# A streaming encoder on eight cores: products of ones in TensorE's waits, and another limit of weight slabs under way

## The edit

SyncE's limit becomes a table by slab: three under way ahead of XQ 0 (the queries to the memory), no limit from XQ 0 to FF1 15, so that there only a free buffer is waited for, and four from FF1 16 on. TensorE gets 21 products of f32 ones by ones (128 x 128 by 256 columns), whose results nobody reads, in nine places, ahead of waits: before the score's read-back, in the state-space loop at three rounds, around the injection of the states, ahead of OUT, XO and FF1, and around the norm between XO and FF1. It also waits for that norm's last add (sub_ready) between two groups of them.

```diff
@@ -56,7 +56,7 @@
 
 
 RING = 12
-UNDER_WAY = 3
+UNDER_WAY = [3 if t < SLAB["XQ", 0] else 4 if t > SLAB["FF1", 15] else None for t in range(NSLAB)]
 STAGE_BUFFERS, TOKEN_BUFFERS, SCORE_BUFFERS, GATE_BUFFERS, NORM_BUFFERS, MEMORY_BUFFERS = (
     range(12, 16), range(16, 21), range(21, 24), range(24, 27), range(27, 30), range(30, 36))
 BUFFERS = 36
@@ -351,8 +351,9 @@
             def slab(t):
                 if BEFORE[t] is not None:
                     sp.wait_ge(slab_done, BEFORE[t] + 1)
-                if t >= RING:
-                    sp.wait_ge(w_loaded[SLOT[t - UNDER_WAY]], 16 * USES[t - UNDER_WAY])
+                if t >= RING and UNDER_WAY[t]:
+                    landed = t - UNDER_WAY[t]
+                    sp.wait_ge(w_loaded[SLOT[landed]], 16 * USES[landed])
                 sp.dma_start(raw[SLOT[t]][:], a["slabs"][t]).then_inc(w_loaded[SLOT[t]], 16)
 
             def tokens(n):
@@ -1461,12 +1462,18 @@
                           skip_group_check=True)
             last.then_inc(sc_ps, 1)
 
+            def busy(times, b):
+
+                for _ in range(times):
+                    mm(ps[:, b, 256:512], ones[:], ones[:].unsqueeze(1).broadcast_to([P, 2, P]), start=True, stop=True, skip_group_check=True)
+
             def gate_tile(i):
                 name, j = GATES[i]
                 tiles(name, j, j + 1, oH, oL, False)
 
             pe.wait_ge(p_ready, 1)
             pe.wait_ge(tabs_clear, 2)
+            busy(2, 2)
             pe.wait_ge(sc_read, 1)
 
             def turn(n):
@@ -1487,6 +1494,8 @@
 
             def states(r):
                 if r >= 4 and r % 2 == 0:
+                    if r in (14, 16, 18):
+                        busy(1, 3)
                     pe.wait_ge(m_read, r // 2 - 1)
                 for gi in range(2):
                     ch = slice((2 * r + gi) * 16, (2 * r + gi) * 16 + 16)
@@ -1534,12 +1543,14 @@
                 return ps[32 * j:32 * j + 32, 4 + m // 4, (m % 4) * P:(m % 4) * P + OWN], dict(tile_position=(0, 32 * j), skip_group_check=True)
 
             pe.wait_ge(own_done, 1)
+            busy(2, 6)
             pe.wait_ge(inject_ready, 1)
             for m in range(KT):
                 for j in range(4):
                     d_, kw = y_part(m, j)
                     for c in range(2):
                         mm(d_, c_wide[:, c, 4 * m + j], own_s[:, :, c, 4 * m + j], start=(m % 4 == 0 and c == 0), stop=False, **kw)
+            busy(4, 6)
             pe.wait_ge(ch_ready, 1)
             for m in range(KT):
                 for j in range(4):
@@ -1559,6 +1570,7 @@
                 tiles("MK", j0, j1, mmH, mmL, False, cols=NMEM)
 
             squares(1, msq, P)
+            busy(2, 3)
             tiles("OUT", 0, 8, mixH, mixL, True, ready=(mixl_ready, 2), x=mix)
 
             def total(n):
@@ -1627,8 +1639,13 @@
                             last = mm(ps[:, 4 + k // 2, o_:o_ + P], w[:, m, c], p_[:, m], start=(m == 0), stop=(m == 1),
                                       skip_group_check=True)
                     last.then_inc(xv_ps, 1)
+            busy(2, 3)
             tiles("XO", 0, 8, xaH, xaL, True, ready=(xal_ready, 1), free=(mv_cp, 2))
+            busy(2, 3)
             total(2)
+            busy(2, 3)
+            pe.wait_ge(sub_ready, 3)
+            busy(2, 3)
             tiles("FF1", 0, 3, xH, xL, False, ready=(hl_ready, 4), x=xq)
             total(3)
             tiles("FF1", 3, 32, xH, xL, False, x=xq)
```

## The computation

```python
def layer_forward(x, lp, mem_kv, ssm_h, win_kv):
    h = rmsnorm(x, lp['norm_mix_pre'])
    z = h @ lp['w_in']                                  # U, Q, K, V, GS, GA
    u, q, k, v, g_s, g_a = jnp.split(z, [...], axis=-1)
    y_ssm, h_re, h_im = ssm_prompt(u, disc, c_re, c_im)     # or ssm_block with a state
    att, win_k, win_v = swa_prompt(q, k, v, sinks)          # or swa_sample with a cache
    y_ssm = gelu(y_ssm + d * u)
    y_ssm = y_ssm * sigmoid(y_ssm @ lp['w_glu'])                                    # GLU
    mixed = sigmoid(g_s) * (y_ssm @ lp['p_ssm']) + sigmoid(g_a) * (att @ lp['p_att'])  # PSSM, PATT
    x = x + rmsnorm(mixed @ lp['w_out'], lp['norm_mix_post'])                       # OUT
    h = rmsnorm(x, lp['norm_x_pre'])
    x = x + rmsnorm(cross_attention(h, mem_kv[0], mem_kv[1], lp['w_xq'], lp['w_xo']), lp['norm_x_post'])  # XQ, XO
    h = rmsnorm(x, lp['norm_ff_pre'])
    return x + rmsnorm(square(relu(h @ lp['w_ff1'])) @ lp['w_ff2'], lp['norm_ff_post'])  # FF1, FF2

# keys and values of the memory tokens: mm @ w_xk (MK), mm @ w_xv (MV)
```

## Baseline

| What | Value |
|---|---|
| time, median of 3 runs (lowest to highest) | 448.95 us (446.46 to 449.41) |
| the profiled execution's own time | 445.45 us |
| its span, on the slowest core (core 0) | 443.7 us |
| spans of the eight cores | 431.2 to 443.7 us |
| TensorE busy, VectorE busy | 356.8 us (80%), 364.1 us (82%) |
| DMA: bytes, mean rate | 100.86 MB, 227 GB/s |
| share of slabs in the chain that ended last | 21% |
| eight f32 products of 128 columns in the chain (L1377, from 40.65 us) | 1.71 us |

### Its profile

How to read it: one execution, slowest core, us unless ns; L and a number is a source line. 1 busy time by engine, 2 the same in 40 slices (tenths; PEclk the granted TensorE clock), 3 DMA queues, 4 the chain that set the end, 5 groups by cost and what they waited for, 6 DMA issues and landing times.

```text
span 443.7 us, 11858 instructions; the slowest of 8 cores (431.2 to 443.7 us)
## 1 busy us (share of the span) xinstructions
PE 356.8 (80%) x5195; PEld 283.4 (64%) x5202; DVE 364.1 (82%) x540; ACT 133.3 (30%) x309; POOL 48.2 (11%) x42
## 2 busy tenths in 40 slices
PE   0897779899877669986979798999977297999773
PEld 0343455368655547665979698984466197899763
DVE  5979857999689999579989979969995889776554
ACT  5475788510253342250212221211030312100001
POOL 6000000053024544500000000000000000000000
PEclk9998999999969998778899989999999579899997
DMA  7997100498974443158899989898989899888980
GB/s 182 331 318 247 47 1 0 144 268 271 293 233 144 144 142 96 52 189 285 238 326 280 300 294 278 264 275 281 307 260 329 254 295 281 289 264 269 297 291 30
DMA packets 28361, 100.86 MB, mean 227 GB/s; under 512 B 3532, under 2 KB 4428, under 8 KB 27796
## 3 DMA queue, kind: packets, MB, share of 16 engines
q1 hardware_dynamic: 28308, 100.09, 71.2%
HBM read 96.82 MB, written 3.25 MB: 226 GB/s over the span
## 4 chain that ended last, share of the span: by engine, by line
PE 39%; DVE 27%; DMA 21%; ACT 6%; issue 5%; SPq 2%; DVEq 0%; ACTq 0%
DMA raw<-in_slabs 21%; PE ps L1308 17%; DVE raw L799 5%; PE ps L1614 5%; PE ps L1356 3%; PE ps L1296 3%; DVE mb L1034 2%; PE ps L1627 2%; PE ps L1401 2%; DVE r_b L1020 2%; PE ps L1495 2%; DVE pp L917 1%; DVE pp L927 1%; PE ps L1452 1%; PE ps L1508 1%
## 5 line engine op out<-in xcount | busy, mean ns | idle before, releaser
L799 DVE TENSOR_TENSOR raw<-raw 128x1024 f16<-128x1024 f32 x132 | 172.9, 1371 | 25.7 <-DMA raw<-in_slabs 25.5
L1356 PE MATMUL ps<-raw,hH 128*128 128x512 f16 (+3 forms) x155 | 50.8, 397 | 17.2 <-DVE raw L799 12.4
L1356 PEld LDWEIGHTS ps<-raw,hH 128*128 128x128 f16 (+1 forms) x160 | 16.5, 103 | 38.4 <-issue 15.0
L1308 PE MATMUL ps<-xH,raw 128*128 128x72 f16 x640 | 36.3, 206 | 5.3 <-DVE xL L1220 4.8
L1308 PEld LDWEIGHTS ps<-xH,raw 128*128 128x128 bf16 (+1 forms) x640 | 35.7, 106 | 6.0 <-DVE xL L1220 5.0
L1308 PE MATMUL ps<-xL,raw 128*128 128x72 f16 x320 | 35.9, 206 | 4.0 <-issue 4.0
L461 POOL TENSOR_TENSOR raw<-raw 128x1024 f16<-128x1024 f32 x16 | 30.3, 1898 | 54.5 <-DVE own_s L935 23.1
L1308 PEld LDWEIGHTS ps<-xL,raw 128*128 128x128 bf16 x320 | 33.1, 106 | 3.9 <-issue 3.9
L1356 PE MATMUL ps<-raw,hL 128*128 128x512 bf16 (+1 forms) x80 | 32.3, 403 | 0.6 <-issue 0.4
L1308 PE MATMUL ps<-fH,raw 128*128 128x72 bf16 x384 | 27.0, 198 | 5.5 <-DVE raw L799 5.4
L1308 PEld LDWEIGHTS ps<-fH,raw 128*128 128x128 bf16 (+1 forms) x384 | 25.6, 100 | 6.7 <-DVE raw L799 6.5
(11 more groups left out here) (323 smaller groups left out, 840.5 us busy)
## 6 DMA issues: line engine op xcount, KB each, us to landing
raw<-in_slabs SPq DMA_DIRECT2D x164, 512.0 KB, 5.7
x_stage<-in_x_tiles SPq DMA_DIRECT2D x4, 512.0 KB, 8.7
u_tok<-in_x_rows SPq DMA_DIRECT2D x3, 512.0 KB, 6.4
rows<-in_x_rows SPq DMA_DIRECT2D x2, 512.0 KB
mem_x<-in_mem_tiles SPq DMA_DIRECT2D x2, 512.0 KB, 8.3
smk<-in_mem_k SPq DMA_DIRECT2D x1, 1024.0 KB, 9.0
smv<-in_mem_v SPq DMA_DIRECT2D x1, 1024.0 KB, 10.2
out_mem_k_new<-mkT SPq DMA_DIRECT2D x1, 1024.0 KB, 8.2
```

What stands on the lines that cost most here:

```text
L799: v.tensor_tensor(low(t), raw[SLOT[t]][:], high(t), ALU.subtract).then_inc(low_dve, 1)
L1308: last = mm(out, w[:, c], x[:, k0 + k], start=(start and k == 0 and p == 0), stop=(stop and k == KT - 1 and p == len(parts) - 1))
L1356: last = mm(out[:, half], x[:, k], w[:, c], start=(k == 0 and p == 0), stop=(k == KT - 1 and p == 2))
```

## A guess before measuring

The prediction took the kernel to wait for weights from about 264 us to the end. Middle 4 us and tail 3 us sum to 7, plus 1 for the products of ones: 448.95 less 8 is 441 us, range 432 to 449.

## Timing with the edit

The edit saved 0.65% of the run time.

The change gained next to nothing. Beside the kernel before it took 446.82 us against 447.51 (medians of 20 runs); the ratio is 0.9935, 95% interval 0.9906 to 0.9965, about 3 us. On another chip it was 1.0015, interval 0.9967 to 1.0063, which is no gain that can be told from none. The slabs do come much faster, and TensorE no longer waits for them. It now waits for its own instructions.

What follows compares the result with a forecast made beforehand.

Steps and rivals of the forecast that it cites:

- 5% was taken: From 264 to 347 us, the middle: slabs 5% faster with the open queue, 83 us become 79, 4 us earlier.
- The 346 GB/s: Rate read for the first twelve slabs, thought unlimited, against 282 GB/s later; showed unused rate, though 346 itself wasn't expected.
- the term of the tail: Behind the middle: a fourth slab under way gives 3 to 4%, 3 us of 85.
- The term of the middle: XQ 0 to FF1 15, open queue: 4 us earlier, taken by the path through VectorE's slab waits of 2.05 and 3.19 us.
- one microsecond was counted: State-space stage: products of ones may win or cost a microsecond; one counted as won.
- The clock rose as forecast: Products of ones can raise TensorE's clock of 0.50 between 352 and 360 us.
- lost in waiting, as forecast: What TensorE wins by the higher clock is lost again in waiting for slabs.
- The rival given for slower: Eight cores' open queues lengthen each other's packets, urgent slabs land later, ones delay ready work: 455 us; slower by over 1% 0.11.

## Afterwards

### Why the prediction was wrong

The main cause: TensorE's instructions come in blocks of 16 KB (the profile's page lists their queue, q8, beside the slabs' queue on the same 16 DMA engines), and with four slabs under way these blocks come late. TensorE then stops after 256 instructions, and goes on 1.41 us after its next block has landed (median of 58 stops). From the add behind XO to the last add, which is the time of FF1 and FF2, the change took TensorE's waits for slabs from 4.9 to 0 us, and these stops from 5.4 to 11.6 us (medians of the cores). That stretch stayed at 88 us, and the kernel at a ratio of 0.9935 (0.9906 to 0.9965) on one chip and 1.0015 (0.9967 to 1.0063) on another. When the slabs of FF1 and FF2 moved an eighth of their bytes (all but ten of them; the rest of those weights is left out), the stops were gone and the stretch took 73.9 us.

- That the DMA engines could bring slabs faster than three under way did was right, and forecast too small: 5% was taken, and between 264 and 347 us core 2 went from 278 to 314 GB/s, 13%. The 346 GB/s that were taken as the sign of unused rate, from 16 to 24 us, came with four slabs and other inputs under way, and not with twelve slabs.
- The step that failed is the term of the tail: 3 us were to be won by a fourth slab under way from FF1 16 on. It had the wrong sign, for the instructions that share the DMA engines were priced at nothing. With three slabs under way there and all else as in the change, the kernel took 437.98 us where the change took 442.30 us on the same chip; the stretch from the add behind XO to the last add was 81.5 us against 86.2, and the stops 5.3 us against 11.1. The slabs that the open queue had brought ahead were enough for three (0.8 us of waits for slabs).
- The term of the middle counted 4 us out of VectorE's waits for slabs ahead of the norm behind XO. Its size was about right, its path in part. With the products of ones in both, opening the queue from XQ 0 to FF1 15 took the kernel from 440.94 to 436.43 us on one chip. But about half of what VectorE won ahead of the norm got through. Counted from the add behind OUT, it began that norm's first sum 4.2 us sooner in the changed kernel (60.8 us against 65.0, means of the cores). XO's own products ended as late as before (62.8 us against 62.6), and the norm's second sum needs them, so the add behind XO came 2.3 us sooner (67.4 us against 69.7; by the medians 68.2 against 69.4). The prediction took it that the path follows VectorE, and didn't ask what would end last in its place. The rest of what the open queue wins lies behind that add, where the forecast didn't look for it: with three slabs under way in FF1 and FF2 that stretch took 82.6 us with the middle open and 88.5 us without. So it is in part luck that the size came out.
- The products of ones: one microsecond was counted, and none can be shown. Alone, with three slabs under way throughout, they gave 1.0011 (0.9969 to 1.0054). The clock rose as forecast (0.93 to 0.98 on core 2 from 347 to 432 us), and what TensorE won by it there (73.04 us busy before, 68.61 after) was lost in waiting, as forecast, though for instructions and not for slabs. Whether the products of ones add something to the kernel with three slabs in the tail wasn't tried.
- The rival given for slower, that open queues lengthen packets and urgent slabs land late, named the right place, full DMA engines, but the wrong victim: no slab was late, the instructions were.

On the first chip the sign was right, with 3 us in place of 8: what the open queue won, the fourth slab for the most part took back (4.5 and 4.3 us on the two other chips). The page before had the clue: it lists the queue of instructions with 0.67 MB, and in core 2's chain of waits before, behind 350 us, there are already pieces called issue, about 1 to 2 us long (1.92 us at 372.53). They weren't priced.

The Trainium skill, in "Runtime: NRT & Kernel Launch", section "Instruction fetch mechanics", says that instructions are refilled in blocks of 16 KiB, each of 256 instructions, over a DMA queue of the engine's sequencer while the block before is executed, and that a crossing is "mostly hidden". The trace agrees on the block and the queue: 41 packets, 0.67 MB, and a stop every 256 instructions. It doesn't agree on hidden where slabs fill the DMA engines: in the stretch from the add behind XO to the last add the stops took 11.6 us of 88.3. With the slabs' bytes cut to an eighth (54 GB/s on core 2 from 345 to 420 us) it was hidden entirely.

What stays open is how a block is held up. Its packet alone takes hardly longer (a median of 0.99 us in that stretch after, 0.93 before), so it seems to wait before it starts; the trace doesn't show when it was asked for. Nor is it shown which part of the way the blocks and the slabs contend for.

### What to carry to other kernels

A transfer limit can have a second customer. Here TensorE, running a long straight program, fetched its instructions over the DMA engines that brought its weights, and three slabs under way served it better than four (437.98 us against 442.30). So give the queue only as much as the compute needs, and no more. When "issue" pieces stand in the chain at equal counts of instructions, compare their ends with the landings of the instruction queue; if they match, choose the depth by the sum of these pieces, and not by the transfer rate. And before a wait is counted as won, look what ends next behind it: here XO's products stood about 2.4 us before VectorE, and of 4.2 us 2.3 got through.

### What the hardware showed beyond what was expected

After a stop, TensorE went on 1.27 to 1.53 us after a block of its instructions had landed (8 in 10 of 58 stops, median 1.41). And eight cores that read at once got more with open queues than with three slabs under way each: between 264 and 347 us the cores of the changed kernel had 312 to 324 GB/s at a DMA share of 0.97 to 1.00, those of the kernel before 275 to 291 GB/s at 0.88 to 0.93.
